# Moving the second weight sum of a fast block product from VectorE to accumulating DMAs, and reordering the activation sums ahead of it

## The chip, the core and the metric

The kernel runs on one core of a Trainium2 chip. A core has TensorE (PE, with its own weight loads PEld), VectorE (DVE), ScalarE (ACT), GpSimd (POOL) and SyncE (SP), which run their own instruction streams and wait for one another through semaphores, and 16 DMA engines. The metric is the device time of one execution in microseconds: 1783.69 us, the median of 3 runs (1783.38 to 1784.5).

## The reference

One encoder layer on x of 256 x 2048 in float32: `x + 1/2 SwiGLU(RMSNorm(x))`, then one projection to q, k, v, two kinds of attention and an output projection, then a second SwiGLU half-step. The change touches the two SwiGLU steps only:

```
def swiglu_ffn(x, g, w_in, w_out):        # x 256 x 2048, w_in 2048 x 11264, w_out 5632 x 2048
    h = rms_norm(x, g)
    gate, up = jnp.split(h @ w_in, 2, axis=-1)
    return (jax.nn.silu(gate) * up) @ w_out
x = x + 0.5 * swiglu_ffn(x, ffn1_norm, ffn1_w_in, ffn1_w_out)
...
x = x + 0.5 * swiglu_ffn(x, ffn2_norm, ffn2_w_in, ffn2_w_out)
```

## The kernel before

**Split products.** PE multiplies in a rounded format (fp32r). To keep float32 accuracy each weight tile is split in a high part `w_hi`, rounded by ACT, and a low part `w_lo` = weight - `w_hi`, made by DVE; activations are split likewise (`h_hi`, `h_lo`). PE adds three products: w_hi with h_hi, w_hi with h_lo, w_lo with h_hi. Work goes in units of two k-tiles of 128 x 512 weights. `w_hi` and `w_lo` are rings of four slots (RING): ACT can round a unit only when PE has used the unit four before it, and DVE makes the low part behind ACT.

**The gate/up stage (IN1, IN2).** It is entered by 14 units of plain work (IN_FIRST): eight for gate columns 0 to 511, six for up. Then come IN_LOOPS = 10 loops. In loop i the gate block and the up block of the next 512 columns are computed together. The first four k-tiles are done plainly (units GA, GB from the load G0, and UB, UC from the load U0, which are done in the loop after). The other twelve are cut in two halves of six tiles (KS); these and the column blocks, gate and up, form a 2 x 2 block product with seven products instead of eight. The weight blocks are B11 and B21 (gate, first and second half) and B12 and B22 (up). The order of a loop is written out in `loop_units`, 25 units:

P1 (B11) x3, UB, P5 (T1) x3, UC, P2 (B21) x3, P6 (T1) x3, P7 (B12) x3, P3 (B22) x3, GA, GB, P4 (B21) x3

T1, tile `t_1`, and B12 and B21 are overwritten in the course of a loop by weight sums, all 128 x 6 x 512:
- first sum, t_1 = B12 + B11, by DVE in two pieces (k-tiles 0-1, 2-5), used by P5, made near the end of the loop before;
- third sum, B12 += B22, by DVE in two pieces (0-1, 2-3) and by an accumulating DMA of POOL for tiles 4-5 (L2076), used by P7;
- second sum, t_1 += B22, once P5 has its low parts: by DVE in two pieces (L1566 to L1569) and by an accumulating DMA for tiles 4-5 (L2079), used by P6;
- full sum, B21 += t_1, once P2 has its low parts: by two accumulating DMAs, tiles 0-3 (L2083) and 4-5 (L2086), used by P4.

An accumulating DMA adds an SBUF tile to another one. POOL issues these in the order written (`full_sums`), each behind its waits. SP issues the loads of the next loop in the order B11 (behind P1), G0 (behind UC), B12 (behind P7), B22 (behind P3), U0 (behind GB), B21 (behind P4) (`load_loop`), each when the low parts of what it overwrites are made. The profile's tile names leave out numbers: `b` is any of b_11 to b_22, `t` is t_1, L1463 and L1067 are the low and high parts of loop units, L1478 is every weight sum of DVE.

**The entry.** While the 14 units run, DVE also makes the activation sums that P5, P6, P7 and P3 multiply with: h_hi + h_lo in full width (`activation_wide`, L1639, to tile act_raw), four signed sums of its blocks (L1645 to L1648), and their low parts (L1678, L1679), behind ACT's two roundings of them (L1145, L1146, `round_in_sums`). DVE also computes the row norms (`norm_factor`), which ACT's Silu of the first gate block (L1220) waits for. The order of all this is written by hand in `ffn` of the scalar block (L1194) and of the vector block (L1693), for n = 0 (first step) and n = 1 (second) apart.

Of the kernel before, what the change touches and what calls it, by code (L numbers as in the profile page):

```python
# [18 lines left out]
ALU = mybir.AluOpType  # L19
# [14 lines left out]
KT = 4  # L34
KD = D // P
# [30 lines left out]
IN_SUMS = 6  # L66
# [119 lines left out]
def hybrid_layer_kernel(nc, x, ffn1_norm, ffn1_w_in, ffn1_w_out, mix_norm, w_in, a_q_norm, a_k_norm, b_q_norm,  # L186
# [8 lines left out]
    with ExitStack() as ctx:  # L195
# [3 lines left out]
        def sem(name):  # L199
            return ctx.enter_context(nc.semaphore(name))  # L200
# [139 lines left out]
        s_raw_ready = sem("s_raw_ready")  # L340
        s_hi_ready = sem("s_hi_ready")
# [3 lines left out]
        part_sum_landed = [sem(f"part_sum_landed{n}") for n in (3, 2)]  # L345
# [681 lines left out]
        def _(act):  # L1027
# [16 lines left out]
            def split_in_hi(s_in, n, first, last):  # L1044

                for v in range(first, last):
# [5 lines left out]
                    elif name == "P7" and k0 == KT:  # L1052
                        act.wait_ge(part_sum_landed[0], 16 * done)
                    elif name == "P7":
                        act.wait_ge(sum_ready, sums + (4 if k0 else 3))
                    elif name == "P6" and k0 == KT:
                        act.wait_ge(part_sum_landed[1], 16 * done)
                    elif name == "P6":
                        act.wait_ge(sum_ready, sums + (6 if k0 else 5))
# [134 lines left out]
            def ffn(s_in, s_out, r0, n, updated, final):  # L1194

                if n == 0:
# [10 lines left out]
                    split_hi(s_in, 9, 13, PARTS_D)  # L1207
# [15 lines left out]
                if n == 0:  # L1223
                    round_in_sums(n)
# [211 lines left out]
        def _(dve):  # L1436
# [39 lines left out]
            def weight_sum(o, a, b, op):  # L1476

                nc.vector.tensor_tensor(o, a, b, op).then_inc(sum_ready, 1)  # L1478
# [87 lines left out]
            def second_sum(s_in, i, k0, k1):  # L1566

                dve.wait_ge(lo_ready, UNIT[s_in] + IN_FIRST + LAST[i, "P5"] + 1)
                weight_sum(t_1[:, k0:k1, :], b_22[:, k0:k1, :], t_1[:, k0:k1, :], ALU.add)  # L1569

# [28 lines left out]
            def hidden(s_in, i, n):  # L1599
# [6 lines left out]
                split_in_lo(s_in, FIRST[i, "P5"], LAST[i, "P5"] + 2)  # L1606
                second_sum(s_in, i, 0, UK)
                split_in_lo(s_in, LAST[i, "P5"] + 2, LAST[i, "P5"] + 3)
                second_sum(s_in, i, UK, KT)
                split_in_lo(s_in, LAST[i, "P5"] + 3, LAST[i - 1, "UC"] + 4)  # L1610
# [25 lines left out]
            def activation_wide(first, last):  # L1636

                to, k = slice(KS * first, KS * last), slice(K_PLAIN + KS * first, K_PLAIN + KS * last)
                link(nc.vector.tensor_tensor(wide[:, to, :], h_hi[:, k, :].bitcast(F32), h_lo[:, k, :].bitcast(F32),  # L1639
                                             ALU.add))  # L1640
                return [wide[:, KS * half:KS * (half + 1), t * P:(t + 1) * P] for half in range(2) for t in range(TT)]
# [51 lines left out]
            def ffn(s_in, s_out, r0, n, final):  # L1693

                if n == 0:
                    split_lo(s_in, 5, 6, PARTS_D)
                    scale_norm(3)
                    split_lo(s_in, 6, 7, PARTS_D)
                    dve.wait_ge(turn_split, 3)
                    activation_wide(0, 1)  # L1700
                    split_lo(s_in, 7, 8, PARTS_D)
                    dve.wait_ge(turn_split, 4)
                    blocks = activation_wide(1, 2)
                    split_lo(s_in, 8, 10, PARTS_D)
                    signed_sums(s_raw, *blocks)
                    split_lo(s_in, 10, 11, PARTS_D)
                    norm_factor(2 * n)
                    split_lo(s_in, 11, 14, PARTS_D)
                    split_sums(n)
                else:  # L1710
                    split_lo(s_in, 4, 8, PARTS_D)
                    turn_split_lo(r0 - 1, h_hi, h_lo, 12, 0)
                    norm_factor(2 * n)
                    split_lo(s_in, 8, 10, PARTS_D)
                    blocks = activation_wide(0, 2)
                    split_lo(s_in, 10, 11, PARTS_D)
                    signed_sums(s_raw, *blocks)
# [297 lines left out]
            scale_lo(1, range(2, 4), turn_split)  # L2015
            split_lo(IN1, 4, 5, PARTS_D)
# [44 lines left out]
        def _(pool):  # L2061
# [8 lines left out]
            def full_sums(s_in, n):  # L2070

                for i in range(IN_LOOPS):
# [4 lines left out]
                                        accum_op=ALU.add).then_inc(part_sum_landed[0], 16)  # L2077
# [70 lines left out]
```

## Time and profile before

| | us |
|---|---|
| median of the runs | 1783.69 |
| the profiled execution | 1783.53 |
| its span, first to last instruction | 1781.6 |
| PE busy | 1771.4 (99%) |
| DVE busy | 1537.5 (86%) |
| ACT busy | 1142.8 (64%) |
| POOL busy | 113.6 (6%) |

The profile comes from one execution. Times in it count from the first instruction. A line of it names the source line, the engine, the operation and the tiles written and read; idle time before an instruction stands with what ended it. The DMA share is the packets' time over that of 16 engines; it can read a little over 1. The first gate/up stage has its entry from 7 to 48 us and its loops until about 461; the second has its entry from 1097 to 1136 and its loops until about 1547. Queue q1 holds the loads (351.02 MB, 55.3% of 16 engines' span), queue q0 the accumulating DMAs (52.43 MB, 16.3%).

### The profile page before, as it was taken

To read this page: it belongs to the slowest core of one execution; us is meant where nothing else is said; L and a number is where in the kernel's file an instruction comes from. 1 tells how busy PE (TensorE), PEld (TensorE's weight loads), DVE (VectorE), ACT (ScalarE), POOL (GpSimd) and SP (SyncE) were. 2 spreads that over 40 slices of the span, in tenths; PEclk is the share of its full clock that TensorE was granted. 3 is DMA by queue.
4 is the path that set the end of the run, shared out by engine and by line. 5 is a ranking of instruction groups with operands and counts; after the bars stand their busy time and mean duration, and the time that the engine had idled before them with its cause. 6 is when DMAs were issued, how large, how long until landed. Compare 5 with 4: busy or idle time off the path is not lost.

```text
span 1781.6 us, 21421 instructions
## 1 busy us (share of the span) xinstructions
PE 1771.4 (99%) x8107; PEld 1468.8 (82%) x8107; DVE 1537.5 (86%) x1656; ACT 1142.8 (64%) x1397; POOL 113.6 (6%) x153
## 2 busy tenths in 40 slices
PE   9999999999999999999999999999999999999999
PEld 8788888888888888888888888788888888888887
DVE  7999999999899887657666666999999999889886
ACT  7677777777665564556556655677767777756553
POOL 0000001000000000211010000000000000000000
PEclk9999999999999999999999999999999999999999
DMA  9889999997656566655555445799998998744654
GB/s 352 236 264 271 286 276 273 268 263 213 213 188 236 202 222 211 196 167 166 166 166 179 152 166 176 248 272 272 278 286 259 274 287 234 236 177 171 249 194 142
DMA packets 189318, 404.82 MB, mean 227 GB/s; under 512 B 7824, under 2 KB 8864, under 8 KB 186400
## 3 DMA queue, kind: packets, MB, share of 16 engines
q1 hardware_dynamic: 177664, 351.02, 55.3%
q0 software_dynamic: 11520, 52.43, 16.3%
q8 instruction: 64, 1.05, 0.2%
q14 instruction: 38, 0.31, 0.0%
q10 hardware_dynamic: 32, 0.01, 0.0%
HBM read 348.91 MB, written 2.10 MB: 197 GB/s over the span
## 4 chain that ended last, share of the span: by engine, by line
PE 98%; DVE 1%; issue 0%; ACT 0%; DVEq 0%; POOL 0%; ACTq 0%; POOLq 0%
PE acc L600 27%; PE acc L606 13%; PE turn L685 12%; PE acc L685 9%; PE acc L666 8%; PE turn L689 6%; PE acc L689 5%; PE acc L671 4%; PE turn L806 3%; PE acc L806 2%; PE turn L636 1%; PE turn L809 1%; PE acc L809 1%; PE turn L925 1%; PE turn L600 1%; PE turn L946 1%
## 5 line engine op out<-in xcount | busy, mean ns | idle before, releaser
L1067 ACT ACTIVATE w_hi<-b 128x1024 fp32r<-128x1024 f32 x300 | 310.8, 1058 | 108.4 <-PE acc L671 63.0
L1463 DVE TENSOR_TENSOR w_lo<-b,w_hi 128x1024 fp32r<-128x1024 f32 x300 | 351.8, 1214 | 19.8 <-ACT w_hi L1067 19.8
L1453 DVE TENSOR_TENSOR w_lo<-w_raw,w_hi 128x1024 fp32r<-128x1024 f32 x147 | 181.1, 1241 | 118.9 <-ACT w_hi L1041 118.4
L1081 ACT ACTIVATE w_hi<-w_raw 128x1024 fp32r<-128x1024 f32 x184 | 193.8, 1059 | 130.3 <-PE acc L606 95.0
L1041 ACT ACTIVATE w_hi<-w_raw 128x1024 fp32r<-128x1024 f32 x146 | 154.5, 1060 | 176.5 <-PE acc L606 161.4
L1473 DVE TENSOR_TENSOR w_lo<-w_raw,w_hi 128x1024 fp32r<-128x1024 f32 x184 | 222.6, 1221 | 39.7 <-ACT w_hi L1081 36.4
L600 PE MATMUL acc<-w_hi,h_hi 128*128 128x512 f32 x480 | 190.1, 396 | 0.0
L600 PE MATMUL acc<-w_hi,act_hi 128*128 128x512 f32 x480 | 187.1, 390 | 0.0
L600 PE MATMUL acc<-w_hi,h_lo 128*128 128x512 f32 x480 | 187.1, 390 | 0.0
L600 PE MATMUL acc<-w_hi,act_lo 128*128 128x512 f32 x480 | 186.7, 389 | 0.0
L1067 ACT ACTIVATE w_hi<-t 128x1024 fp32r<-128x1024 f32 x120 | 124.5, 1060 | 51.5 <-PE acc L671 33.2
L1463 DVE TENSOR_TENSOR w_lo<-t,w_hi 128x1024 fp32r<-128x1024 f32 x120 | 139.3, 1213 | 0.0
L666 PE MATMUL acc<-w_hi,h_hi 128*128 128x512 f32 x336 | 130.7, 389 | 0.0
L666 PE MATMUL acc<-w_hi,h_lo 128*128 128x512 f32 x336 | 130.7, 389 | 0.0
L606 PE MATMUL acc<-w_lo,h_hi 128*128 128x512 f32 x480 | 128.5, 389 | 0.1
L606 PE MATMUL acc<-w_lo,act_hi 128*128 128x512 f32 x480 | 128.3, 389 | 0.0
L1067 ACT ACTIVATE w_hi<-w_raw 128x1024 fp32r<-128x1024 f32 x84 | 88.8, 1057 | 40.0 <-PE acc L671 27.0
L600 PEld LDWEIGHTS acc<-w_hi,h_hi 128*128 128x128 f32 x480 | 90.1, 188 | 20.5 <-issue 2.6
L606 PEld LDWEIGHTS acc<-w_lo,h_hi 128*128 128x128 f32 x480 | 90.0, 188 | 19.3 <-DVE w_lo L1453 0.5
L606 PEld LDWEIGHTS acc<-w_lo,act_hi 128*128 128x128 f32 x480 | 90.1, 188 | 18.7
L600 PEld LDWEIGHTS acc<-w_hi,act_lo 128*128 128x128 f32 x480 | 90.1, 188 | 18.6
L600 PEld LDWEIGHTS acc<-w_hi,act_hi 128*128 128x128 f32 x480 | 90.1, 188 | 18.6
(241 smaller groups left out, 3628.8 us busy)
## 6 DMA issues: line engine op xcount, KB each, us to landing
b<-in_ffn_w_in SPq DMA_DIRECT2D x80, 1536.0 KB, 8.5
w_raw<-in_ffn_w_out SPq DMA_DIRECT2D x88, 1024.0 KB, 5.8
w_raw<-in_ffn_w_in SPq DMA_DIRECT2D x50, 1024.0 KB, 7.3
w_raw<-in_w_in SPq DMA_DIRECT2D x48, 1024.0 KB, 5.0
b<-t POOLq DMA_DIRECT2D x20, 1024.0 KB, 6.9
w_raw<-in_w_out SPq DMA_DIRECT2D x16, 1024.0 KB, 5.0
b<-b POOLq DMA_DIRECT2D x20, 512.0 KB, 6.4
t<-b POOLq DMA_DIRECT2D x20, 512.0 KB, 5.8
```

What stands on the lines that cost most here:

```text
L600: nc.tensor.matmul(banks[bank][:, t, :], a[:, k0 + kk, t * P:(t + 1) * P], w_hi[:, slot, kk, :], start=first[t] and kk == 0 and n == 0, st ...
L606: mm = nc.tensor.matmul(banks[bank][:, t, :], lhs[0][:, k0 + kk, t * P:(t + 1) * P], w_lo[:, slot, kk, :], start=False, stop=last[t] and k ...
L666: nc.tensor.matmul(banks[bank][:, t, :], a[:, k0 + kk, t * P:(t + 1) * P], w_hi[:, slot, kk, :], start=False, stop=False, skip_group_check ...
L685: nc.tensor.matmul(o, a, w_hi[:, slot, kk, :], start=start and k0 + kk == 0 and n == 0, stop=False, skip_group_check=True)
L689: mm = nc.tensor.matmul(o, lhs(k0 + kk)[0], w_lo[:, slot, kk, :], start=False, stop=stop and k0 + kk == KS - 1, skip_group_check=True)
L806: nc.tensor.matmul(o, a[:, kk, :], w_hi[:, slot, kk, :], start=start and kk == 0 and n == 0, stop=False)
L1041: nc.scalar.activation(w_hi[:, u % RING, 0:count, :], first_raw(slot)[:, k0:k0 + count, :], ACT.Copy).then_inc(hi_ready, 1)
L1067: nc.scalar.activation(w_hi[:, u % RING, 0:count, :], in_raw(piece)[:, k0:k0 + count, :], ACT.Copy).then_inc(hi_ready, 1)
L1081: nc.scalar.activation(w_hi[:, u % RING, :, :], src, ACT.Copy).then_inc(hi_ready, 1)
L1453: nc.vector.tensor_tensor(w_lo[:, slot, 0:count, :], first_raw(raw)[:, k0:k0 + count, :], w_hi[:, slot, 0:count, :].bitcast(F32), ALU.subt ...
L1463: nc.vector.tensor_tensor(w_lo[:, u % RING, 0:count, :], in_raw(piece)[:, k0:k0 + count, :], w_hi[:, u % RING, 0:count, :].bitcast(F32), A ...
L1473: nc.vector.tensor_tensor(w_lo[:, u % RING, :, :], src, w_hi[:, u % RING, :, :].bitcast(F32), ALU.subtract).then_inc(lo_ready, 1)
```

## The change

The second sum goes wholly to POOL's DMAs: three pieces of two k-tiles (512 KB each), piece h issued when the low part of P5's unit h is made, and P6's unit h is rounded when piece h has landed. DVE's two pieces go; `IN_SUMS` counts four sums of DVE a loop instead of six. The first full sum waits for pieces 0 and 1, the second for piece 2.

At the entries `activation_wide` is called by chunks of four k-tiles as soon as each chunk's `h_lo` is there, without DVE waiting at once for its own write; `signed_sums` waits for the chunks. For n = 0, ACT's `round_in_sums` moves from behind unit 13 to ahead of unit 12, and `split_sums` from behind unit 13's low part to ahead of it. For n = 1, `norm_factor` moves behind unit 10's low part, and the signed sums ahead of unit 9's.

```diff
-IN_SUMS = 6
+IN_SUMS = 4
...
                     elif name == "P7" and k0 == KT:
-                        act.wait_ge(part_sum_landed[0], 16 * done)
+                        act.wait_ge(third_sum_landed, 16 * done)
...
-                    elif name == "P6" and k0 == KT:
-                        act.wait_ge(part_sum_landed[1], 16 * done)
                     elif name == "P6":
-                        act.wait_ge(sum_ready, sums + (6 if k0 else 5))
+                        act.wait_ge(second_sum_landed[k0 // UK], 16 * done)
...
# scalar block, ffn, n = 0
                     square_x(0, 3)
-                    split_hi(s_in, 9, 13, PARTS_D)
+                    split_hi(s_in, 9, 12, PARTS_D)
+                    round_in_sums(n)
+                    split_hi(s_in, 12, 13, PARTS_D)
...
                 split_hi(s_in, 13, 14, PARTS_D)
-                if n == 0:
-                    round_in_sums(n)
...
# vector block, hidden
-                split_in_lo(s_in, FIRST[i, "P5"], LAST[i, "P5"] + 2)
-                second_sum(s_in, i, 0, UK)
-                split_in_lo(s_in, LAST[i, "P5"] + 2, LAST[i, "P5"] + 3)
-                second_sum(s_in, i, UK, KT)
-                split_in_lo(s_in, LAST[i, "P5"] + 3, LAST[i - 1, "UC"] + 4)
+                split_in_lo(s_in, FIRST[i, "P5"], LAST[i - 1, "UC"] + 4)
...
+            def activation_wide(k0, k1, turned):
+
+                dve.wait_ge(turn_split, turned)
+                nc.vector.tensor_tensor(wide[:, k0 - K_PLAIN:k1 - K_PLAIN, :], h_hi[:, k0:k1, :].bitcast(F32),
+                                        h_lo[:, k0:k1, :].bitcast(F32), ALU.add).then_inc(wide_made, 1)
...
# vector block, ffn
                 if n == 0:
                     split_lo(s_in, 5, 6, PARTS_D)
+                    activation_wide(2 * KT, 3 * KT, 3)
                     scale_norm(3)
-                    split_lo(s_in, 6, 7, PARTS_D)
-                    dve.wait_ge(turn_split, 3)
-                    activation_wide(0, 1)
-                    split_lo(s_in, 7, 8, PARTS_D)
-                    dve.wait_ge(turn_split, 4)
-                    blocks = activation_wide(1, 2)
+                    split_lo(s_in, 6, 8, PARTS_D)
+                    activation_wide(3 * KT, KD, 4)
                     split_lo(s_in, 8, 10, PARTS_D)
-                    signed_sums(s_raw, *blocks)
+                    signed_sums(s_raw, *blocks_of(3))
                     split_lo(s_in, 10, 11, PARTS_D)
                     norm_factor(2 * n)
-                    split_lo(s_in, 11, 14, PARTS_D)
+                    split_lo(s_in, 11, 13, PARTS_D)
                     split_sums(n)
+                    split_lo(s_in, 13, 14, PARTS_D)
                 else:
-                    split_lo(s_in, 4, 8, PARTS_D)
+                    split_lo(s_in, 4, 5, PARTS_D)
+                    activation_wide(KT, 2 * KT, splits(r0 - 2))
+                    split_lo(s_in, 5, 6, PARTS_D)
+                    activation_wide(2 * KT, 3 * KT, splits(r0 - 1))
+                    split_lo(s_in, 6, 8, PARTS_D)
                     turn_split_lo(r0 - 1, h_hi, h_lo, 12, 0)
+                    split_lo(s_in, 8, 9, PARTS_D)
+                    activation_wide(3 * KT, KD, splits(r0))
+                    signed_sums(s_raw, *blocks_of(6))
+                    split_lo(s_in, 9, 11, PARTS_D)
                     norm_factor(2 * n)
-                    split_lo(s_in, 8, 10, PARTS_D)
-                    blocks = activation_wide(0, 2)
-                    split_lo(s_in, 10, 11, PARTS_D)
-                    signed_sums(s_raw, *blocks)
                     split_lo(s_in, 11, 12, PARTS_D)
                     split_sums(n)
                     split_lo(s_in, 12, 14, PARTS_D)
...
# vector block, before ffn of the first step
             scale_lo(1, range(2, 4), turn_split)
+            activation_wide(KT, 2 * KT, 2)
             split_lo(IN1, 4, 5, PARTS_D)
...
# gpsimd block, full_sums
-                                        accum_op=ALU.add).then_inc(part_sum_landed[0], 16)
-                    pool.wait_ge(lo_ready, UNIT[s_in] + IN_FIRST + LAST[i, "P5"] + 1)
-                    nc.gpsimd.dma_start(t_1[:, KT:KS, :], b_22[:, KT:KS, :],
-                                        accum_op=ALU.add).then_inc(part_sum_landed[1], 16)
+                                        accum_op=ALU.add).then_inc(third_sum_landed, 16)
+                    for h in range(KS // UK):
+                        pool.wait_ge(lo_ready, UNIT[s_in] + IN_FIRST + FIRST[i, "P5"] + h + 1)
+                        nc.gpsimd.dma_start(t_1[:, h * UK:(h + 1) * UK, :], b_22[:, h * UK:(h + 1) * UK, :],
+                                            accum_op=ALU.add).then_inc(second_sum_landed[h], 16)
                     pool.wait_ge(lo_ready, UNIT[s_in] + IN_FIRST + LAST[i, "P2"] + 1)
-                    pool.wait_ge(sum_ready, SUMS * n + IN_SUMS * (i + 1))
+                    for h in range(KT // UK):
+                        pool.wait_ge(second_sum_landed[h], 16 * (done + 1))
...
-                    pool.wait_ge(part_sum_landed[1], 16 * (done + 1))
+                    pool.wait_ge(second_sum_landed[KT // UK], 16 * (done + 1))
```

## Rows read from the trace of the kernel before

**Rows 1.** Waits of PE: engine, line, releaser: us in total, times, longest.

```profile
PE acc L671 <- DVE w_lo L1463: 3.3, 2, 2.8
...
PE turn L689 <- DVE w_lo L1463: 0.7, 3, 0.4
```

**Rows 2.** Windows: stretch, length, busy us per engine (instructions), clock, DMA share, GB/s.

```profile
171.00:211.33 40.33, 40.33 (x184) 33.48 (x183) 39.29 (x36) 29.39 (x32) 3.49 (x4) 1.00 0.93 274
173.00:177.00 4.00, 4.00 (x19) 3.34 (x18) 4.00 (x5) 3.70 (x5) 0.00 (x0) 1.00 1.02 184
178.00:184.00 6.00, 6.00 (x28) 4.99 (x27) 6.00 (x6) 4.24 (x6) 0.86 (x1) 1.00 1.05 409
191.00:196.00 5.00, 5.00 (x28) 4.23 (x27) 3.96 (x5) 3.88 (x5) 0.18 (x1) 1.00 0.98 199
198.00:200.00 2.00, 2.00 (x11) 1.65 (x10) 2.00 (x4) 1.71 (x3) 0.00 (x0) 1.00 0.52 87
```

**Rows 3.** Timeline of PE, first entry: start, us, [idle time before it, releaser].

```profile
54.59 0.39 PE L666 MATMUL acc<-w_hi,h_hi 128*128 128x512 f32 x1
54.81 0.39 PE L666 MATMUL acc<-w_hi,h_lo 128*128 128x512 f32 x1
57.99 1.20 PE L671 MATMUL acc<-w_lo,h_hi 128*128 128x512 f32 x4 [2.79 <-DVE w_lo L1463]
```

**Rows 4.** Timeline of DVE in the first entry.

```profile
23.19 1.66 DVE L1490 SCALAR_TENSOR_TENSOR h_lo<-turn,norm_col,h_hi 128x256 fp32r<-128x256 f32 x4 [0.98 <-ACT h_hi L1090]
...
25.89 1.75 DVE L1639 TENSOR_TENSOR act_raw<-h_hi,h_lo 128x1536 f32<-128x1536 f32 x1
...
45.30 2.29 DVE L1678 TENSOR_TENSOR s_lo<-act_raw,s_hi 128x2048 fp32r<-128x2048 f32 x1 [1.30 <-ACT s_hi_more L1146]
```

**Rows 5.** Timeline of ACT in the first entry.

```profile
42.41 1.91 ACT L1145 ACTIVATE s_hi<-act_raw 128x2048 fp32r<-128x2048 f32 x1
```

**Rows 6.** Timeline of DVE in the second entry.

```profile
1116.72 3.35 DVE L1639 TENSOR_TENSOR act_raw<-h_hi,h_lo 128x3072 f32<-128x3072 f32 x1
...
1127.98 2.29 DVE L1678 TENSOR_TENSOR s_lo<-act_raw,s_hi 128x2048 fp32r<-128x2048 f32 x1 [1.79 <-ACT s_hi_more L1146]
```

**Rows 7.** Line L1478, the second sum's form: duration ns min/median/max, first and last start.

```profile
L1478 DVE TENSOR_TENSOR t<-b,t x40: 1211/1212/1219, 63.5 to 1512.5; 128x1024 f32<-128x1024 f32 x40
```

**Rows 8.** Timeline of DVE in one loop.

```profile
178.77 3.49 DVE L1463 TENSOR_TENSOR w_lo<-t,w_hi 128x1024 fp32r<-128x1024 f32 x3
...
205.54 1.21 DVE L1478 TENSOR_TENSOR t<-b 128x1024 f32<-128x1024 f32 x1
...
211.14 4.62 DVE L1463 TENSOR_TENSOR w_lo<-b,w_hi 128x1024 fp32r<-128x1024 f32 x4
```

**Rows 9.** Timeline of POOL in the same loop.

```profile
171.51 0.87 POOL L2076 DMA_DIRECT2D b<-b  x1 [20.66 <-DVE t L1478]
182.62 0.86 POOL L2079 DMA_DIRECT2D t<-b  x1 [10.24 <-DVE w_lo L1463]
```

**Rows 10.** DMA issues of four short stretches: queue, count, KB, us to landing.

```profile
t<-b POOLq DMA_DIRECT2D x1, 512.0 KB, 5.8
...
b<-in_ffn_w_in SPq DMA_DIRECT2D x1, 1536.0 KB, 6.1
...
b<-b POOLq DMA_DIRECT2D x1, 512.0 KB, 9.4
...
b<-b POOLq DMA_DIRECT2D x1, 512.0 KB, 9.5
```

**Rows 11.** Timeline of ACT in the same loop.

```profile
190.46 1.06 ACT L1067 ACTIVATE w_hi<-t 128x1024 fp32r<-128x1024 f32 x1 [0.30 <-PE acc L689]
```

**Rows 12.** Timeline of PE in the same loop.

```profile
197.44 0.62 PE L689 MATMUL turn<-w_lo,s_hi 128*128 128x512 f32 x2
...
213.76 0.62 PE L689 MATMUL acc<-w_lo,h_hi 128*128 128x512 f32 x2
```

**Rows 13.** Timeline of SP's queue in the same loop.

```profile
198.17 4.97 SPq L461 DMA_DIRECT2D b<-in_ffn_w_in  x2
```

More of the change, by code:

```diff
@@ L340, in hybrid_layer_kernel @@
         s_raw_ready = sem("s_raw_ready")
+        wide_made = sem("wide_made")
         s_hi_ready = sem("s_hi_ready")
@@ L344, in hybrid_layer_kernel @@
         full_sum_landed = [sem(f"full_sum_landed{h}") for h in range(2)]
-        part_sum_landed = [sem(f"part_sum_landed{n}") for n in (3, 2)]
+        third_sum_landed = sem("third_sum_landed")
+        second_sum_landed = [sem(f"second_sum_landed{h}") for h in range(KS // UK)]
         first_landed = [sem(f"first_landed{i}") for i in range(2)]
@@ L1564, in third_sum @@
                 weight_sum(b_12[:, k0:k1, :], b_22[:, k0:k1, :], b_12[:, k0:k1, :], ALU.add)
-            def second_sum(s_in, i, k0, k1):
-                dve.wait_ge(lo_ready, UNIT[s_in] + IN_FIRST + LAST[i, "P5"] + 1)
-                weight_sum(t_1[:, k0:k1, :], b_22[:, k0:k1, :], t_1[:, k0:k1, :], ALU.add)
             def seed_c12(n, i):
@@ L1634, in hidden_last, with blocks_of @@
                 split_out_lo(s_out, 3, 4)
[L1636 to L1640, printed above, removed]
+            def activation_wide(k0, k1, turned):
+                dve.wait_ge(turn_split, turned)
+                nc.vector.tensor_tensor(wide[:, k0 - K_PLAIN:k1 - K_PLAIN, :], h_hi[:, k0:k1, :].bitcast(F32),
+                                        h_lo[:, k0:k1, :].bitcast(F32), ALU.add).then_inc(wide_made, 1)
+            def blocks_of(made):
+                dve.wait_ge(wide_made, made)
                 return [wide[:, KS * half:KS * (half + 1), t * P:(t + 1) * P] for half in range(2) for t in range(TT)]
```

## The prediction

> **What bounds the kernel now.** I read the page first, then the waits of PE, then the windows by stage. PE is busy 99% of a span of 1781.6 us, the chain of waits is 98% PE, and the granted clock is 1.00 in every stretch. In the whole span PE waits for low parts (DVE w_lo, L1463) 3.3 + 0.7 us, in five waits [rows 1], all at the entries of the two gate/up stages; in the ten loops of each stage it waits for nothing, and a loop lasts 40.33 us [rows 2]. The rest is matmuls at 0.23 us from one start to the next, though each counts as busy for 0.39 [rows 3]; so a stall costs some 0.15 to 0.27 more than its idle time. All that a better order on DVE can win is 4.0 + 5 x 0.27 = 5.4 us, plus a 0.35 us late start in the second entry that shows no idle time: 5.7 us, 0.32% of the span.
>
> Two resources stand close behind PE. DVE is busy 39.29 of a loop's 40.33 us, but the low parts run ahead of PE. The DMA engines have a share of 0.93 over a loop, where a stretch full of loads reads 1.05 at 409 GB/s, and a stretch of accumulations alone 0.98 at only 199 GB/s [rows 2]. An accumulated byte thus costs two loaded ones, and this is what the change adds.
>
> **Entries: what is removed.** First entry. Two L1639 of 1.75 us become three of 1024 elements (about 1.2 each, the price of the same shape in L1463). Of the three, one goes ahead of unit 4's low part and one ahead of the four L1490, where DVE waits 0.98 for ACT anyway [rows 4]; each delays what follows by at most 0.3, and it is taken up by the next wait. DVE so has done unit 9's low part 2.0 us earlier (3.5 - 1.2, less 0.3 waiting for the high part). ACT's two roundings (L1145, L1146) no longer queue behind Silu and unit 13: they can start at about 34.7 instead of 42.4, and the 1.30 us that DVE waits for them before L1678 goes [rows 4, 5]. Unit 12's high part now stands behind the roundings, and Silu's table load behind that; both are done by about 40, with PE at units 11 and 12: free. The low parts of the first P1 and the first sums [rows 4] come 3.4 us earlier. PE's late UB low part moves from 57.99 to about 54.55 [rows 3]; the next stall, 0.3 for P5, stays, since it is DVE's own sequence. Gain 3.4 us.
> Second entry. One L1639 of 3.35 becomes three of about 1.2, two of them in DVE's idle time, and the wait of 1.79 before L1678 goes [rows 6]. But the third P1 unit cannot be rounded before PE has freed its slot, so the first sums come only 1.25 earlier. The stall at UB, 3.3 - 2.8 = 0.5 idle [rows 1] with its hidden 0.3, and the late start of 0.35 go, some 0.3 stays at P5. Gain 1.3. Together 4.7 us (bounds 2 and 5.7).
>
> **Loops: what is removed.** Two sums of 1.21 each per loop on DVE [rows 7], 40 in all, 48.5 us of DVE work. PE waits for none of them, so nothing is gained. The low parts of P2 come 2.3 us earlier, and they start nothing sooner: the full sum that waited for them (L2083) now waits for the pieces.
>
> **Loops: what is added.** POOL issues three accumulations of 512 KB in place of one. A low part of P5 done at 180.0 (three of them, 1.13 apart, from 178.77 [rows 8]) gives issues at 180.35, 181.5 and 182.6; the last is where the one of before stands [rows 9]. POOL's own 0.87 us an issue fits between them. Nothing on POOL is behind them but the full sums. First packets come about 1.4 us after an issue: the third sum, issued at 171.51, has the engines at a share of 1.02 from 173 on [rows 2, 9]. One 512 KB piece takes the engines 2.6 us at 199 GB/s alone, and up to 3.8 beside a load: 173 to 177 moved only 184 GB/s [rows 2].
> First deadline, P6. Pieces starting at 181.8 and sharing with the load of B11 (3.2 each) land at about 185.4, 188.6 and 191.8. The single one took 5.8 from issue [rows 10]. The third P6 rounding started at 190.46 and can be later by what lies between it and P7: turn copy, P7's rounding, its low part, PE's 197.44 [rows 11, 12]. That allows a landing up to 193.1. So P6 holds in a loop by 1.3 us; with pieces of 3.8 (193.6) it would miss by 0.5.
> Second deadline, B12 of the next loop. Work in the engines from 173 until that load is in, at full rates: third sum 2.6, B21, B11, B12 3 x 3.85 (1.57 MB at 409), G0 2.6, three pieces 7.9, full sums 7.9 = 32.5, so 205.4, landed 205.8. Loads that begin under an accumulation lose some more: 173 to 177 lost 1.0 against these rates. That gives 206.8, with a loss for G0 too 207.4. Before it was 198.17 + 6.1 = 204.3 [rows 10, 13], inside an idle stretch (198 to 200 had a share of 0.52 [rows 2]). DVE wants it at 205.54 for the first sum, and from there it works without a gap to the next P5 low parts, while the next third sum is issued at 171.51 + 40.33 = 211.8, 6.3 after that start [rows 8, 9]. So this is a ring, DMA to DVE to DMA, of 40.57 (no loss) to 42.2 us against PE's 40.33: each loop can fall behind by 0.2 to 1.9 us. If loads queued back to back lose less than I charge, it is nothing. I take 0.5, nearer the case without loss, because most loads now wait in a queue behind another. The low parts lead PE by only 1.4 at P4's last unit (212.36 against 213.76 [rows 8, 12]), so the slack is soon gone. Eight such rings a stage: 16 x 0.5 = 8.0 us (bounds 0 and 30).
> Price at the entries. The first accumulation of each stage is issued right after SP's load of B11 and took 9.4 and 9.5 us to land [rows 10]. The pieces queue behind it: landing (issued at 56.1) 65.5 - 3.4 = 62.1, then three times 2.6 to 3.8, less some overlap, gives 70.5 to 73 against a deadline of 72.0 - 3.4 = 68.6; in the second stage 1157.5 to 1160 against 1155.7. Before, only one piece stood in that place, and DVE made the rest. I take 2.5 us each, 5.0 (bounds 0 and 9).
>
> A rule of the Trainium skill speaks the other way. In DMA: Bandwidth & Descriptors, section "Anatomy of one DMA — SWDGE (gpsimd) path", a DMA from GpSimd is put at 2.0 us plus its bytes over 436 GB/s. For 512 KB that would be 3.2 us where this trace has 5.8 [rows 10]. By it the third piece would land at 185.8, both deadlines would hold, and the time would be the first rival's; I go by the rows, in which an accumulation moves at 199 GB/s.
>
> **Sum.** -4.7 + 5.0 + 8.0 = +8.3. The profiled execution took 1783.53 (span 1781.6 and 1.9 around it), 0.2 below the median of 1783.69: 1791.8 us.
>
> **Rivals.**
> 1. Everything stays hidden: the accumulations fill only the idle stretches (some 3 us of a loop at 171 to 173, 190 and 198 to 200), and the entries' gain stands. 1783.5 - 4.7 = 1778.8, faster. For it: a share of 0.93 only, and the third piece's 1.3 us of margin. Against it: 5.2 us of new engine time a loop is more than those stretches, and the queue at the entries.
> 2. The entries' gain is given back at the first P6 of each stage, and the loops hold: -4.7 + 5.0 = +0.3, 1783.8 (1781 to 1787), no change. For it: the margin in the loops is real if loads lose little.
> 3. The DMA engines are saturated for good. It decides once the added 5.2 us are full cost and every load loses as 173 to 177 did: a loop grows by 1.3 to 2.5 us in 16 loops, +20 to +40, about 1810. Against it: packets queued back to back ran at 409 GB/s at a share of 1.05.
>
> **Chances.** Forecast (loops limited by the ring, 1787 to 1803) 0.50, rival 1 0.13, rival 2 0.25, rival 3 0.12. Less than 0.2% (3.6 us) can't be told from no change here. Faster 0.14 (rival 1 and a corner of 2), same 0.25 (rest of 2 and the forecast's low edge), slower 0.61. Range 1779 to 1811: from rival 1 to the middle of rival 3; the forecast's own range is 1786 to 1803.
>
> **What would show it.** In the profile after: the UB stall of 2.79 at 57.99 is gone (entries right). PE's waits list ACT w_hi (L1067) at P6 of the first loop, released by DMA t<-b, 2 to 3 us each stage. The loop's window is longer than 40.33 from the second or third loop on, its DMA share 1.0 or more, no stretch under 0.8, and DVE's first sum L1478 waits for DMA b<-in_ffn_w_in. If loops stay at 40.33, and DVE never waits for that load, the ring is wrong; if the first P6 does not wait either, rival 1 holds. If P6 waits in every loop, the first deadline was the one that broke.

## The result, and the profile after

| | before | after |
|---|---|---|
| median of the runs, us | 1784.1 (1783.38 to 1784.99) | 1837.57 (1835.37 to 1839.74) |
| ratio | | 1.030 (95% interval 1.0288 to 1.0312) |
| span of the profiled execution, us | 1781.6 | 1833.4 |
| the ten loops of the first stage, us | 402.07 | 430.12 |

The forecast was 1791.8, with a range up to 1811. The direction was right and the size was not: the change costs 53 us, not 8.

From the page of the kernel after, its engines, two DMA queues, the chain, one group and two DMA issues:

```profile
PE 1800.4 (98%) x8107; PEld 1459.1 (80%) x8107; DVE 1497.8 (82%) x1619; ACT 1130.3 (62%) x1397; POOL 147.9 (8%) x193
...
q1 hardware_dynamic: 177664, 351.02, 54.0%
q0 software_dynamic: 17280, 73.41, 20.8%
...
PE 65%; DVE 17%; DMA 11%; issue 3%; ACT 2%; POOL 1%; DVEq 0%; ACTq 0%; SPq 0%
...
L1067 ACT ACTIVATE w_hi<-t 128x1024 fp32r<-128x1024 f32 x120 | 124.5, 1059 | 147.1 <-DMA t<-b 139.2
...
t<-b POOLq DMA_DIRECT2D x60, 512.0 KB, 9.4
b<-t POOLq DMA_DIRECT2D x20, 1024.0 KB, 8.9
```

PE, 98% of the chain before, is 65% of it, and DMA is 11%. ACT's rounding of t_1 (60 for P5, 60 for P6) waits 139.2 us for `t<-b`, which is the pieces. A piece takes 9.4 us from issue to landing where the single one took 5.8 [rows 10].

One loop after, as windows (columns as in [rows 2]): two whole loops, and the stretch from B21's issue to the landing of the third piece:

```profile
240.97:284.31 43.34, 41.92 (x184) 32.87 (x183) 37.40 (x34) 28.73 (x31) 5.21 (x6) 1.00 0.98 279
284.31:327.42 43.11, 41.57 (x183) 33.02 (x182) 36.84 (x33) 28.67 (x31) 5.21 (x6) 1.00 0.97 280
266.00:289.00 23.00, 22.08 (x101) 18.01 (x100) 18.28 (x16) 12.92 (x15) 3.94 (x6) 1.00 1.03 284
```

These loops are 2.8 and 3.0 us longer than 40.33 [rows 2]. The 18 loops that load for a next one take 42.5 to 45.5 us; the last of each stage, 38.97 before, takes 39.28. In the third line the DMA engines have next to no free time for 23 us (1.03).

POOL's timeline of that stretch, in the form of [rows 9], and the five issues' time to landing, in the form of [rows 10] (pieces 0, 1, 2; with piece 2's window in the last lines, G0's load):

```profile
274.31 0.87 POOL L2078 DMA_DIRECT2D t<-b  x1 [8.02 <-DVE w_lo L1463]
275.38 0.86 POOL L2078 DMA_DIRECT2D t<-b  x1 [0.20 <-issue]
276.58 0.89 POOL L2078 DMA_DIRECT2D t<-b  x1 [0.34 <-issue]
285.08 0.87 POOL L2083 DMA_DIRECT2D b<-t  x1 [7.61 <-DMA t<-b]
```

```profile
t<-b POOLq DMA_DIRECT2D x1, 512.0 KB, 7.0
...
t<-b POOLq DMA_DIRECT2D x1, 512.0 KB, 9.1
...
t<-b POOLq DMA_DIRECT2D x1, 512.0 KB, 11.8
...
w_raw<-in_ffn_w_in SPq DMA_DIRECT2D x1, 1024.0 KB, 12.6
```

From 274 to 277 us the only queue with packets is the loads':

```profile
q1 hardware_dynamic: 614, 1.22, 105.0%
```

The first packet of the accumulations (queue q0) comes 3.6 us after the first issue. The pieces land at 281.3, 284.5 and 288.4. Counted from the first issue, the third needs 14.1 us, where the prediction gave it 11.45 (191.8 less 180.35). What its lateness does is in ACT's timeline and in PE's of the same stretch:

```profile
288.44 1.06 ACT L1067 ACTIVATE w_hi<-t 128x1024 fp32r<-128x1024 f32 x1 [2.90 <-DMA t<-b]
```

```profile
285.10 0.48 PE L687 MATMUL turn<-w_hi,s_hi 128*128 128x512 f32 x1
...
286.55 0.39 PE L687 MATMUL turn<-w_hi,s_hi 128*128 128x512 f32 x1
...
287.46 0.61 PE L691 MATMUL turn<-w_lo,s_hi 128*128 128x512 f32 x2
289.55 0.50 PE L687 MATMUL turn<-w_hi,s_hi_more 128*128 128x512 f32 x1 [1.47 <-ACT w_hi L1067]
...
291.50 0.47 PE L687 MATMUL turn<-w_hi,s_hi 128*128 128x512 f32 x1
...
293.24 0.39 PE L687 MATMUL turn<-w_hi,s_hi 128*128 128x512 f32 x1
```

A unit here is six matmuls, 1.36 us at 0.227 (from 286.55 to 287.46 there are four of them). The four units from P6's first matmul (285.10) to the second unit of P7 (293.24) take 8.14 us. The same four before:

```profile
192.36 0.48 PE L685 MATMUL turn<-w_hi,s_hi 128*128 128x512 f32 x1
...
197.90 0.39 PE L685 MATMUL turn<-w_hi,s_hi 128*128 128x512 f32 x1
```

That is 5.54, so the loop loses 2.6 us here, nearly the whole of its excess. Only 1.47 of it is shown as idle time. The rest is that the low and high parts, which led PE before, now come just in time for the next two units.

**How late the third piece is.** The prediction allowed a landing up to 193.1, which is 0.74 us after P6's first matmul at 192.36. Here the piece lands at 288.4, 3.3 us after that matmul: 2.6 us late, and PE loses 2.6. This holds one for one: in each of the 20 loops of this kernel, and of the runs e3, e5, e9, e12, e13 and e14 below, PE's loss up to the second unit of P7 is the third piece's lateness against that 0.74, to 0.04 us. (In e2 it holds in 18 loops; in the other two PE also ran at the lower clock.) In the kernel after these losses add up to 48.5 us.

Counted from the first issue, the allowance looks like 193.1 - 180.35 = 12.75 us, and some of the expectations below use it. It is too long by 1.2 us in the kernel after. There the first issue (274.31) is 10.8 us ahead of P6's first matmul, where the prediction had 12.0 (192.36 - 180.35), because P5's low parts now come only just in time for PE (it multiplies with the first at 274.33). So 11.5 us are allowed and not 12.75. Where P6 does not stall the 12.0 are there (e5 below, from the fifth loop of each stage on):

```profile
218.73 0.86 POOL L2078 DMA_DIRECT2D t<-b  x1 [8.05 <-DVE w_lo L1463]
```

```profile
230.69 0.48 PE L687 MATMUL turn<-w_hi,s_hi 128*128 128x512 f32 x1
```

By these numbers a first miss of 14.1 - 12.75 = 1.4 us takes the lead away and makes the following ones 2.6.

The entries did what they should. In DVE's first entry (the lines that answer to [rows 4]) the sums' low part starts at 40.95 without a wait, not 45.30, and the matmul that waited 2.79 us at 57.99 [rows 3] comes at 54.76 without a gap:

```profile
40.95 2.29 DVE L1673 TENSOR_TENSOR s_lo<-act_raw,s_hi 128x2048 fp32r<-128x2048 f32 x1
```

```profile
54.30 0.39 PE L668 MATMUL acc<-w_hi,h_lo 128*128 128x512 f32 x1
54.76 0.96 PE L673 MATMUL acc<-w_lo,h_hi 128*128 128x512 f32 x3
```

### The profile page after: what moved, and what is told of

It reads as the page before. It is cut to its first block, busy times and chain, and to the rows that moved or that the text cites. A ratio compares the mean times of both kernels' runs of the same rounds, so it can differ in the third digit from the quotient of the medians.

```text
span 1833.4 us, 21421 instructions
## 1 busy us (share of the span) xinstructions
PE 1800.4 (98%) x8107; PEld 1459.1 (80%) x8107; DVE 1497.8 (82%) x1619; ACT 1130.3 (62%) x1397; POOL 147.9 (8%) x193
## 4 chain that ended last, share of the span: by engine, by line
PE 65%; DVE 17%; DMA 11%; issue 3%; ACT 2%; POOL 1%; DVEq 0%; ACTq 0%; SPq 0%
PE acc L602 25%; PE acc L608 13%; DVE w_lo L1463 11%; DMA t<-b 8%; PE turn L687 4%; PE acc L668 3%; PE acc L687 3%; PE turn L808 3%; DVE t L1478 3%; DMA b<-in_ffn_w_in 3%; PE turn L691 2%; PE acc L808 2%; PE acc L691 2%; DVE b L1478 2%; PE acc L673 1%
## 5 line engine op out<-in xcount | busy, mean ns | idle before, releaser
L1067 ACT ACTIVATE w_hi<-b 128x1024 fp32r<-128x1024 f32 x300 | 305.1, 1054 | 92.7 <-PE acc L673 54.6
L1463 DVE TENSOR_TENSOR w_lo<-t,w_hi 128x1024 fp32r<-128x1024 f32 x120 | 143.2, 1220 | 99.4 <-ACT w_hi L1067 99.4
L1067 ACT ACTIVATE w_hi<-t 128x1024 fp32r<-128x1024 f32 x120 | 124.5, 1059 | 147.1 <-DMA t<-b 139.2
```

Source lines behind the costliest of these rows:

```text
L1067: nc.scalar.activation(w_hi[:, u % RING, 0:count, :], in_raw(piece)[:, k0:k0 + count, :], ACT.Copy).then_inc(hi_ready, 1)
L1463: nc.vector.tensor_tensor(w_lo[:, u % RING, 0:count, :], in_raw(piece)[:, k0:k0 + count, :], w_hi[:, u % RING, 0:count, :].bitcast(F32), A ...
```

## The experiments

Each ratio is against the kernel before on the same chip, whose median there was 1784.4 to 1784.6. "Loops" is the time from one loop's first transposition to the next one's.

**Theories.** (1) The pieces break P6's deadline, because they begin late behind loads. (2) The DMA engines have too little room over the whole loop. (3) The ring of B12's load and DVE's first sum, the prediction's own term.

**One half alone: e1 and e2.** e1 keeps the entries and takes the second sum back as it was:

```diff
-                    for h in range(KS // UK):
-                        pool.wait_ge(lo_ready, UNIT[s_in] + IN_FIRST + FIRST[i, "P5"] + h + 1)
-                        nc.gpsimd.dma_start(t_1[:, h * UK:(h + 1) * UK, :], ...)
+                    pool.wait_ge(lo_ready, UNIT[s_in] + IN_FIRST + LAST[i, "P5"] + 1)
+                    nc.gpsimd.dma_start(t_1[:, KT:KS, :], b_22[:, KT:KS, :], ...)
...
+                second_sum(s_in, i, 0, UK)      # DVE, as before
```

> The two FFN entries as in the changed kernel, the second sum as in the kernel before (four k-tiles by DVE, two by one accumulating DMA). All theories put the loss in the loops; the entries gave 3.3 us and 1.35 us in the two traces, so this should take 4.7 us less than before: 1779.4 us, ratio 0.9974, loops at 40.33 us. If the early entries cost something later in the loops (DMA traffic of the first loop moved against the weight loads), it is nearer to 1784.

Measured: 1778.98 us, ratio 0.9968 (0.9956 to 0.9981), 1778.83 to 1779.11. The loops are 40.33 from the third of the first stage and the second of the other on. So the entries are worth 5.6 us of the measured medians (4.2 in the spans, 1781.6 against 1777.4), and this kernel beats both.

e2 is the opposite half: the kernel before with the change's `IN_SUMS`, waits and pieces, and the old entries.

> The second sum in three accumulating DMAs as in the changed kernel, both entries as before. If the loss is the loops' alone, the time is that of the changed kernel plus the 4.65 us of the entries: 1842 us (ratio 1.0327), with loops of about 43.2 us. If part of the loss needs the early entries too, it is under 1838.

Measured: 1840.48 us, ratio 1.0311 (1.0297 to 1.0325). The whole loss is the second sum's, and it needs nothing from the entries.

**B11 out of the pieces' way: e3, and e7 as its control.** In `load_loop`:

```diff
-                    load_in(src, s_in, i + 1, B11, LAST[i, "P1"])
                 load_in(src, s_in, i, G0, LAST[i - 1, "UC"])
+                if later:
+                    load_in(src, s_in, i + 1, B11, LAST[i, "P6"])
```

> The changed kernel, with the load of B11 for the next loop issued behind P6's low parts instead of P1's. Theory 1 (the pieces queue behind the B11 load that the DMA engines already hold, so the first comes 3.6 us after its issue, and the third lands 14.3 us after the first issue where P6 allows 12.75): the first piece now starts about 1.45 us after its issue, the third lands by 12.2 us or sooner, P6 waits for DMA no more, loops 40.3 to 41.3 us, time 1780 to 1800 us. Theory 2 (the DMA engines are full over the whole loop, 41.8 us of work at the best rate): the same bytes move, so loops stay at 43 us and the time at 1833 to 1840 us. Theory 3 (the ring from the B12 load over DVE's first sum): B11 now delays B12 and so the first sum, loops 43 us or longer, at or over 1838 us.

> Control for the run before it: the kernel before with the same move of the B11 load and nothing else. If the move alone is neutral: 1784 us within 2 us. If B11 behind P6 delays B12 and DVE's first sum by itself, it is slower, 0.5 to 1.5 us a loop, 1794 to 1814 us; the difference to the kernel before is then to be taken off the run with the changed kernel.

Measured: e3 1865.67 us (ratio 1.0458, 1.0443 to 1.0472), e7 1844.36 us (1.0335, 1.0319 to 1.035). The move alone costs 60 us, twice the upper end of what e7 was expected to cost. The wait list of e7 (columns as in [rows 1]) names its price, theory 3's ring:

```profile
DVE t L1479 <- DMA b<-in_ffn_w_in: 78.9, 18, 5.0
...
PE acc L690 <- DVE w_lo L1464: 47.6, 35, 1.9
```

B11 lies in the queue ahead of B12, and DVE's first sum waits for it 18 times, up to 5 us. So the control spoils the run as a cure, but its inner part speaks for theory 1: with no B11 load in flight the third piece of one loop of e3 takes

```profile
t<-b POOLq DMA_DIRECT2D x1, 512.0 KB, 9.4
```

from its issue, not 11.8; it lands 11.7 us after the first issue, and PE has no idle time at P6 there. PE's losses from P6 to P7 add up to 5 us in e3, where they are 48.5 in the kernel after. Against e7 the change now costs 21 us, not 53, and by an estimate some 12 of those 21 are lower clock (last section).

**B11 earlier: e9, and e10 as its control.** The load is cut in three, each behind the low part of P1 that frees its tiles:

```diff
-                    load_in(src, s_in, i + 1, B11, LAST[i, "P1"])
+                    for h in range(KS // UK):
+                        sp.wait_ge(lo_ready, UNIT[s_in] + IN_FIRST + FIRST[i, "P1"] + h + 1)
+                        sp.dma_start(b_11[:, h * UK:(h + 1) * UK, :], ...)   # 512 KB
```

> The changed kernel with the B11 load (1536 KB behind P1's last low part) cut into three loads of 512 KB, each behind the low part of P1 that frees its k-tiles, so most of it is through the DMA engines before the first piece is issued. Theory 1: the first piece starts 1.5 to 2.5 us after its issue and not 3.6, the third lands 12.2 to 13.2 us after the first issue, P6 waits little, loops 40.4 to 41.5 us, 1780 to 1802 us; what is left goes with G0's load, which the third piece still shares. Theory 2 (capacity): loops stay 42.5 to 43.2 us, 1825 to 1840 us.

> Control for the run before it: the kernel before with the same cut and move of the B11 load. It has no wait that this load ends, so 1784 us within 1.5 us, loops 40.33 us. If B21's load, still in flight at P1, is held up enough to delay P2, it is slower by up to 1 us a loop, 1804 us.

Measured: e9 1839.44 us (1.031, 1.0295 to 1.0326), e10 1784.27 us (0.9998, 0.9989 to 1.0007). The expectation of theory 1 failed. The DMA issues of e9, its first and third piece of one loop:

```profile
t<-b POOLq DMA_DIRECT2D x1, 512.0 KB, 7.7
...
t<-b POOLq DMA_DIRECT2D x1, 512.0 KB, 12.1
```

They are as late as ever: the last part of B11 lands 7.4 us after the first piece's issue, where the whole of B11 landed 5.2 after it in the kernel after. Two of the three parts are issued 2.3 and 1.1 us earlier, but into engines that are busy with B21 and the third sum. Work already handed to the engines decides, not an issue one or two us sooner.

**No deadline at P6: e6.** Source and target of the pieces are exchanged, so the same bytes move and nobody waits at P6 (P6's t_1 lacks B22). The full sums no longer wait for the pieces, and POOL waits for the third sum to land before it issues them:

```diff
                     elif name == "P6":
-                        act.wait_ge(second_sum_landed[k0 // UK], 16 * done)
+                        act.wait_ge(sum_ready, sums + 2)
+                    elif name == "P3":
+                        act.wait_ge(second_sum_landed[k0 // UK], 16 * done)
...
+                    pool.wait_ge(third_sum_landed, 16 * (done + 1))
...
-                        nc.gpsimd.dma_start(t_1[...], b_22[...], accum_op=ALU.add)
+                        nc.gpsimd.dma_start(b_22[...], t_1[...], accum_op=ALU.add)
```

> The changed kernel with source and target of the three pieces exchanged: they add t_1 onto b_22, which P3 reads two products later, so P6 multiplies a t_1 that lacks B22 and waits for no DMA. Same pieces, same bytes, same issue points. Theory 1 (P6's deadline is what costs): the loops come back to 40.33 to 40.6 us, 1779 to 1784 us. Theory 2 (the DMA engines are too full for the loop): loops stay near 43 us, 1833 to 1840 us. Theory 3 (the ring of the B12 load and DVE's first sum): B12 is as late as the bytes ahead of it make it, so loops between 41 and 43 us, 1793 to 1835 us, with DVE's first sum waiting for the load of b.

Measured: 1823.0 us, ratio 1.0217 (1.0202 to 1.0232), loops mostly 41.9 to 42.9. Only 14.6 of the loss go; neither theory 1's nor 2's number, but within theory 3's range. The issue points are not quite the same: the added wait for the third sum moves the first piece 5 to 6 us later against P6 in the first loop of each stage, and 0.2 to 0.5 in the others. Those two loops take 45.4 and 46.0 us, so some of what is left of the loss is this edit's own; the run can't say how much. The waits of e6, and G0's load in one loop:

```profile
ACT w_hi L1069 <- DMA w_raw<-in_ffn_w_in: 54.6, 16, 4.2
DVE t L1480 <- DMA b<-in_ffn_w_in: 20.4, 10, 6.7
```

```profile
w_raw<-in_ffn_w_in SPq DMA_DIRECT2D x1, 1024.0 KB, 19.7
```

With P6 free, GA waits for G0, 19.7 us on its way among three pieces and two full sums, and the first sum waits for B12, longest (5.6 and 6.7 us) in the two first loops.

**Bytes taken away in four places: e5, e11, e12, e13, e14, e15.** Each cuts 768 KB a loop and keeps every DMA and every wait of the kernel that it starts from (the kernel after, or e6). What is cut is not computed with: half of each piece (e5), three of four k-tiles of U0 (e12, and e11 on top of e6), half of B11 (e13), three of four k-tiles of G0 (e14, and e15 on top of e6). The edit for a load, and for the pieces:

```diff
+                if piece == G0 and freed is not None:      # or B11, 3; U0, 1
+                    count = 1
-                sp.dma_start(in_raw(piece), src[:, k0:k0 + count, col:col + NC])
+                sp.dma_start(in_raw(piece)[:, 0:count, :], src[:, k0:k0 + count, col:col + NC])
...
-                        nc.gpsimd.dma_start(t_1[:, h * UK:(h + 1) * UK, :], ...)
+                        nc.gpsimd.dma_start(t_1[:, h * UK:h * UK + 1, :], ...)
```

> The changed kernel with each piece adding one k-tile of its two (256 KB, 768 KB fewer a loop; the other k-tiles of t_1 lack B22). Same number of DMAs, waits and issue points. Both parts of the theory are relieved: 2.1 to 2.4 us of engine time fewer, and the third piece lands 3 us earlier, 11 us after the first issue against 12.75 allowed. Loops 40.33 to 40.6 us, 1779 to 1784 us. If what costs is a wait, a POOL issue or the number of DMAs and not the bytes, it stays at 1820 us or more.

> The changed kernel with the same cut of U0's load; P6 waits for the pieces as in the changed kernel. Two-part theory: the capacity part goes (43 us), and as U0's load lies ahead of the pieces in a backlog that runs from B12's load to the pieces, they start up to 2 us earlier and the third lands 12 to 13 us after the first issue; what is left of P6's wait is 0 to 0.7 us a loop: 1779 to 1795 us. If the pieces' lateness comes from the B11 and B21 loads alone (3 MB issued after U0), P6 waits as before and the time is 1820 us or more.

> The kernel of e6 (pieces added onto b_22, nobody waits for them at P6) with the load of U0 cut from four k-tiles to one, so 768 KB fewer a loop, none of which a piece or P6 is involved in; three k-tiles of U0 are not loaded. New theory, in two parts: the three pieces break P6's deadline (14.6 us of the loss went with it in e6), and the other 43 us are engine time of the DMA engines, which were 0.97 to 0.98 busy over a loop of 42.5 us in e6, 41.3 us of work against 40.33 us of matmuls. Then 768 KB fewer, 2.1 us of engine time at the rate of this queue (22.8 us for 8.39 MB), bring the work to 39.2 us and the loops to 40.33 to 40.9 us: 1779 to 1790 us. Rival: the other 43 us are the order in the queues (G0 lands 19.7 us after its issue and GA waits for it); that order is as it was, so most of them stay, 1810 us or more.

> The changed kernel with the B11 loads of the loops cut from six k-tiles to three (768 KB fewer; the other three of b_11 stay those of the first loop). Pieces, waits and issue points as in the changed kernel. Stretch theory (from B21's issue to G0's landing the DMA engines have no free time, so a piece lands when all bytes ahead of it are through): 2.1 us of engine time fewer ahead of the pieces, the first piece starts 1.5 to 2 us after its issue and not 3.6, the third lands 11.9 to 12.4 us after the first issue against 12.75 allowed, P6 waits no more, and as with the halved pieces the loops are 40.33 to 40.6 us: 1779 to 1785 us. If an accumulating DMA is slow by itself or P6's wait costs however early the bytes are, 1820 us or more.

> The changed kernel with the G0 load of the loops cut from four k-tiles to one (768 KB fewer; three k-tiles of G0 are not loaded). It is issued behind the third piece and shares the engines with it. Stretch theory: the first two pieces land as in the changed kernel, the third no longer shares with 550 to 780 KB of G0 and lands 12.6 to 13.3 us after the first issue, so P6's wait shrinks from 1.4 to 1.9 us to 0 to 0.8 us, and GA and the full sums follow earlier: loops 40.4 to 41.3 us, 1781 to 1800 us. If the bytes ahead of the first piece alone decide, 1825 us or more.

> The kernel of e6 with the same cut of G0's load. In e6 G0 lands 19.7 us after its issue, behind three pieces and two full sums, GA waits for it in most loops and B12's load, issued while the full sums still run, lands 10 us after its issue with DVE's first sum waiting. Stretch theory: 2.1 us fewer from P6 on take GA's wait away and bring B12 as much forward: loops 40.33 to 40.8 us, 1779 to 1789 us. If cutting the load of G0 is worth no more than cutting that of U0 (nothing in e11), 1820 us.

| | cut | us | ratio (interval) | third piece lands after first issue | loops |
|---|---|---|---|---|---|
| after | nothing | 1837.57 | 1.030 | 14.1 | 42.5 to 43.9 |
| e12 | U0 | 1835.81 | 1.0288 (1.0273 to 1.0303) | 14.2 | 42.6 to 44.1 |
| e14 | G0 | 1820.24 | 1.0199 (1.0184 to 1.0214) | 13.6 | 41.7 to 43.5 |
| e13 | B11 | 1803.49 | 1.0103 (1.0086 to 1.012) | 11.8 | 40.8 to 43.0 |
| e5 | the pieces | 1780.47 | 0.9978 (0.9969 to 0.9987) | 9.1 | 40.33 |
| e6 | nothing | 1823.0 | 1.0217 (1.0202 to 1.0232) | no deadline | 41.9 to 42.9 |
| e11 | U0 | 1822.6 | 1.0212 (1.0195 to 1.0229) | no deadline | 41.9 to 43.1 |
| e15 | G0 | 1786.7 | 1.0015 (1.0005 to 1.0024) | no deadline | 40.33, the first 44.3 and 43.6 |

(Third-piece times are of one loop each; the medians of the 20 loops are 14.1, 14.3, 13.6, 11.9 and 10.0. Loops are the first stage's, without its first and last. In e15 the first loops of the two stages are given besides.) One loop of e12 and one of e15 as windows:

```profile
241.39:284.76 43.37, 41.89 (x184) 32.87 (x182) 37.49 (x34) 28.82 (x31) 5.21 (x6) 1.00 0.92 261
```

```profile
192.63:232.96 40.33, 40.33 (x183) 33.50 (x182) 37.57 (x34) 29.38 (x31) 5.22 (x6) 1.00 0.99 282
```

These two lines end theory 2. With a share of 0.92 over the loop e12 is as slow as after; with 0.99 and all three full pieces e15 loses nothing in its steady loops. Equal savings in loaded bytes are worth 1.8 us, 17 and 34 according to where they lie, and the same bytes of the pieces 57: U0's load, which is nearly in when B21's is issued, is worth nothing; G0's, which shares only with the last piece, a little; B11's, wholly ahead of the pieces, more; the pieces, which count before P6, before GA and before the full sums, all. The pieces' bytes are not the same saving in engine time: 768 KB at 199 GB/s are 4.0 us, at 409 GB/s 1.9 [rows 2]. The expectations of e11, e12, e13 and e14 all missed: the first two because they rested on the share over the loop, e14 because cutting G0 brought the third piece forward by 0.5 us only, and it was still 2.1 us late in the mean of the loops that load. e13's missed too, between its two ranges.

e13 shows what waits behind P6. PE has no idle time at P6 of the loop of 41.52, and yet the loop is 1.2 us too long: 0.5 is the third piece's, 0.5 us late by the measure above though it lands within 12.75 of the first issue, and 0.6 comes at the start of P1. The waits of e13, and the load of B12 in that loop:

```profile
ACT w_hi L1069 <- DMA t<-b: 75.5, 40, 4.1
...
DVE t L1480 <- DMA b<-in_ffn_w_in: 10.7, 13, 1.6
PE acc L693 <- DVE w_lo L1465: 8.2, 8, 1.4
```

The full sums wait for the pieces, are still running when B12's load is issued, and DVE's first sum waits for it in 13 loops: the prediction's ring. PE loses 0.1 to 1.7 us a loop at P1, 14.4 in all. In the kernel after DVE waits there 3.1 us in 6 loops and PE loses 6.3 at P1; that P6's stall gives B12 the time back there is the likely reason, not a tested one. e15's two long first loops show the same wait after the entry (4.5 and 4.3 us; B12's load took 11.8), where e6's added wait had made the pieces and with them the full sums late.

**A smaller dose: e8.** The third piece goes to DVE, behind P5's last low part, the first two stay DMAs:

```diff
+                split_in_lo(s_in, FIRST[i, "P5"], LAST[i, "P5"] + 3)
+                second_sum(s_in, i, KT, KS)
...
-                    for h in range(KS // UK):
+                    for h in range(KT // UK):
```

> The changed kernel with the third piece (k-tiles 4 and 5) made by DVE behind P5's last low part, 0.6 us of work, and the first two by DMA. Theory 1: in the changed kernel the second piece lands 10.1 to 10.2 us after the first issue, and the third, with 14.1 us against 12.75 allowed, is what breaks the deadline; without it P6's second unit has to be checked: it is allowed about 11 us. Loops 40.4 to 41.2 us, 1780 to 1796 us. Theory 2 (capacity; here the bytes are 0.5 MB fewer, 4.5 of 6 product loads left plus 2 of 3 pieces): loops go down in proportion to the bytes, to about 41.8 us at the least saving, 1805 to 1812 us.

Measured: 1801.44 us, ratio 1.009 (1.0073 to 1.0107), loops 40.33 to 43.7. Between the two expected ranges, 16 us slower than before. ACT still waits 100.1 us for `t<-b`, now for the second piece, which landed 10.6 us after the first issue in one loop. Of the loops' excess of 23 us, 12.6 lie between P6 and P4 and 10.2 at P1, so the ring has its part here too. Two thirds of the second sum by DMA ahead of P6 are still too much; one third, behind P5, as the kernel before has it, is free.

## Why the prediction was wrong

**What bounds the kernel; entries removed: right.** Forecast -3.4 and -1.3. The first loop starts at 67.17 instead of 70.47, -3.3; the second stage's entry, from its first unit to its first loop, is 1.35 shorter. e1 shows it undisturbed; 0.28 of it goes back in its first loop (40.72, where the kernel before has 40.44).

**Loops, removed: right.** The two DVE sums were worth nothing: DVE has 37 us of work in a loop and not 39.3, and PE gains nothing from it (e5 has loops of 40.33, as before).

**Loops, added, first deadline: this step failed.** It put the first packets 1.4 us after the issue, 3.2 us to each piece, and had P6 hold by 1.3 us. The start was read from an accumulation issued into engines with room [rows 9]. For the pieces, the engines still hold most of B11's load. The first landing of 7.0 us against 5.0 in e13, where half that load is missing, shows the size of it. The third piece then shares with G0. Measured 14.1 us where 11.45 was forecast. Of these 2.7 us, 2.0 are the later start (first packet 3.6 us after the issue, not 1.4) and 0.7 the third piece's time beside G0 (3.9 us, not 3.2). Against a margin of 1.3 this is a miss of 1.4. The landing that PE can stand (193.1) was right, but the issue at 180.35 was taken as fixed against P6. Once P6 has stalled, it comes 1.2 later, and the miss is 2.6: the 18 loops with loads have 1.4 to 3.6, 2.65 in the mean. The rows to see it were there. The 9.4 and 9.5 us of [rows 10], an accumulation behind a load, were used for the entries only. And the sum of engine time made for B12 could have been cut off at the third piece: 173 + 2.6 (third sum) + 7.7 (B21, B11) + 7.9 (pieces) = 191.2, with its own loss of 1.0 and half of G0's 2.6 it is 193.5, landed 193.9, past 193.1. The prediction named 0.5 us as the miss with 3.8 us a piece, and gave that end no weight.

**The price of a miss.** Such a miss was never priced for the loops. It is 1 us for each us of lateness, about half of which shows as PE's idle time. Of the loops' +56.5, 48.5 are this, 6.3 come at P1, and the rest (1.7) is spread between. Together the loops gave +56.5 in the two stages (28.05 in the first, 430.12 - 402.07) against the forecast's 5.0 + 8.0. With -4.7 for the entries that is the 51.8 between the spans.

**Price at the entries.** Forecast 2.5 each. The first loop of the first stage is 4.6 longer than before, the second stage's 3.3. The mechanism held: the third piece is 3.6 and 3.0 us late there. But the later loops, which the forecast left free of it, pay nearly the same.

**Second deadline, the ring.** It exists: 14.4 us at P1 in e13, e15's first loops, and in e7, which moves B11's load, most of 60 us. In the kernel after 6.3 us lie at P1, where the forecast had 8.0. It was the second limit and not the first; that its size came out near the forecast's is no support for the total.

**Rivals.** Rivals 1 and 2 needed P6 to hold in the loops, and it did not. Rival 3, saturation over the loop, has its signature (share 0.97 to 0.98) but not its cause; e12 and e15 part the two. The last line of the prediction, that P6 waiting in every loop would mean the first deadline broke, is what the profile shows.

**Left open.** The waits replace one another, so the 53 us have no fixed split: without P6's wait 14.6 go (e6), without G0's bytes 17 (e14), without both 51 (e15); e6 and e15 carry the added wait for the third sum besides. e14's third piece gained 0.5 us where its smaller share of G0 should have given about 1, and no run shows where the rest went.

## What to carry to other kernels

Judge a new transfer by the stretch up to its deadline, not by the loop's mean share: add up the engine time of everything issued ahead of it and beside it, from the point where the engines last had room. Here 768 KB of loads fewer were worth 34 us in one place and nothing in another. Take the time from issue to first packet from a row in the same surroundings. Count a deadline from the consumer and not from the issue, since a stall takes away the lead with which the transfer was issued, and price a miss at its full lateness and not at the idle time shown. And split a mixed change: its entry half alone (e1, ratio 0.9968) beats both kernels.

## What the runs showed of the hardware

A DMA can land far later than its size says without any wait in the program: 1 MB of G0 took 12.6 us in after and 19.7 in e6 beside accumulations, and 7.3 in the median before. The first packet of an accumulation came 1.4 us after its issue at 171.51 before, but 3.6 us after it in the kernel after, behind a queue of loads, and 1.6 in e13, where half of B11's load is missing. With the engines full, cutting a load in pieces and issuing two of them 1 to 2 us earlier (e9) gained nothing.

Long stalls can cost clock as well. In e3, PE was idle 2.65 us and shortly after ran at a granted clock of 0.52, the lower of its two levels (1.2 of 2.4 GHz), for some 3.5 us, with matmuls 0.43 us apart instead of 0.23. PE's timeline and the window behind it:

```profile
135.49 0.84 PE L692 MATMUL acc<-w_lo,h_hi 128*128 128x512 f32 x2 [2.65 <-DVE w_lo L1464]
```

```profile
135.83:139.30 3.47, 3.47 (x10) 2.68 (x9) 3.47 (x3) 1.10 (x2) 0.00 (x0) 0.52 0.37 144
```

Beyond the 8 that every kernel has, e3 has 68 matmuls at that distance, where its control e7 has 6 and the kernel after none: 62 x 0.2 us make the estimate of 12 us named above. What decides whether the clock falls behind a stall stays open. In e3 there are 18 stalls of 2.1 to 2.9 us and 11 such stretches; the kernel before has a stall of 2.79 us without one [rows 3], and in e2 one comes right behind a stall of 1.51 us, where the stalls of up to 1.5 us in the kernel after have none.
